# The recurrence over chunks of 64 tokens, in 32x32 and 64x64 matmul tiles, on eight cores

## The edit

The chunk of the algorithm is now 64 tokens, two to a step of 128, so there are no products between the two halves of a step and no 128x128 inverse. The matrices of a head's two chunks and of two heads lie in quadrants of 64x64 with the two kinds of keys in opposite partition halves; every matmul but the gates' addresses a tile of 64x64 or 32x32 of the array. VectorE's 15 rounds of substitution are gone: the inverse is built from 1x1 upward in five levels to 32x32, by masked copies, 32x32 transposes on VectorE and 32x32 matmuls, and one more pair of products joins 32 to 64. Masks follow the running product over 64 tokens, without centring. The state is a 64x64 matrix per head without the cross-head parts, and it is carried on twice in a step. GpSimd keeps the key gates and, for reversed streams, one copy of the values. The pipeline is now four steps deep: gates of v+3, low levels of v+2, high levels of v+1, solve and state of v. In each iteration the products that turn the keys to tokens (`tokens`) are issued ahead of the next step's gate products (`gates`), which use the same PSUM banks.

The core of the diff (lines taken out are in the listing above; of the lines put in, the copies out of PSUM on ScalarE, the setup of masks and the orders of the other engines are left out):

```diff
-BLOCK = 16
-LEVELS = range(4, 6)
+HALF = 32
+LEVELS = range(5)
+CHUNK = 64
+GROUPS = 2 * PAIRS
...
+    joint = [part(f"joint{j}") for j in LEVELS]
+    turned = [part(f"turned{j}") for j in LEVELS]
...
+        def gates(self, v):
+            pe = self.eng
+            pe.wait_ge(wda_done, v + 1)
+            for e in range(2):
+                wait(pe, masked[e], v)
+                if v and emits(v - 1):
+                    pe.wait_ge(seen_done[e], v - EMIT)
+            wait(pe, tok_done, 2 * v)
+            for m in range(2):
+                for p in range(PAIRS):
+                    out = front[m][:].rearrange("p c u t -> p (c u t)")[:, p * P:(p + 1) * P]
+                    last = nc.tensor.matmul(out, keep.up[:, m, p * P:(p + 1) * P], wda[:, m, :], start=True, stop=True)
+            last.then_inc(gate_mm, 1)
+        def products(self, query, v, done):
+            for p, c in both:
+                for e in range(2):
+                    for kind in (B, K):
+                        last = nc.tensor.matmul(front[e][rows_of(e ^ kind), c, p, :], bk[v % 2][rows_of(e), p, c, kind, :],
+                                                query[rows_of(e), p, span(c)], start=True, stop=True)
+                    if p == PAIRS - 1 and c == 1:
+                        last.then_inc(done[e], 1)
...
+        def tokens(self, v):
+            pe = self.eng
+            for e in range(2):
+                pe.wait_ge(masked[e], v + 1)
+                if emits(v):
+                    pe.wait_ge(seen_done[e], v - EMIT + 1)
+            for p, c in both:
+                for e in range(2):
+                    for kind in (B, K):
+                        last = nc.tensor.matmul(front[e][rows_of(e ^ kind), c, p, :], bk[v % 2][rows_of(e), p, c, kind, :],
+                                                keep.ident[rows_of(e), rows_of(e)], start=True, stop=True)
+            last.then_inc(tok_mm, 1)
+        def values(self, v):
+            pe = self.eng
+            wait(pe, vals_done, v)
+            if STREAMS[v][1]:
+                pe.wait_ge(back_done, sum(reverse for _, reverse in STREAMS[:v + 1]))
+            for p, c in both:
+                for e in range(2):
+                    at = (back[:, p] if STREAMS[v][1] else seg(rk, T_V + p, v))[rows_of(e), span(c)]
+                    last = nc.tensor.matmul(side_ps[rows_of(1 - e), c, p, :], at, keep.ident[rows_of(e), rows_of(e)],
                                             start=True, stop=True)
+            last.then_inc(vals_mm, 1)
+        def joints(self, v, j, bank, x, done):
+            for p, c in both:
+                for g in range(4):
+                    e, at = g // 2, g % 2 * HALF
+                    here = near[v % 3][e][quarter(g), c, p, at:at + HALF]
+                    rhs = keep.ident[quarter(g), quarter(g)] if x is None else x[quarter(g), c * PAIRS + p, :]
+                    last = nc.tensor.matmul(bank[quarter(g), c * PAIRS + p, :], here, rhs, start=True, stop=True)
+            last.then_inc(done, 1)
+        def inverses(self, j, bank, y, done):
+            for p, c in both:
+                for g in range(4):
+                    i = c * PAIRS + p
+                    last = nc.tensor.matmul(bank[quarter(g), i, :], joint[j][quarter(g), i, :], y[quarter(g), i, :],
+                                            start=True, stop=True)
+            last.then_inc(done, 1)
+        def low_q(self, v, j):
             pe = self.eng
+            if j == 0:
+                for e in range(2):
+                    pe.wait_ge(masked[e], v + 1)
+                wait(pe, low_y_done, 2 * v)
+                self.joints(v, 0, low_ps, None, low_q_mm)
+            elif j == 1:
+                pe.wait_ge(low_q_done, 3 * v + 1)
+                self.joints(v, 1, low_ps, joint[0], low_q_mm)
+            else:
+                pe.wait_ge(low_x_done, 3 * v + 2)
+                self.joints(v, 2, low_ps, turned[1], low_q_mm)
+        def low_y(self, v, j):
             pe = self.eng
+            pe.wait_ge(low_q_done, 3 * v + j + 1)
+            pe.wait_ge(low_x_done, 3 * v + 1) if j == 1 else pe.wait_ge(low_y_done, 2 * v + 1)
+            self.inverses(j, low_ps, turned[0] if j == 1 else inverse[1], low_y_mm)
+        def high_q(self, v, j):
             pe = self.eng
+            wait(pe, full_done, 2 * v)
+            pe.wait_ge(low_x_done, 3 * v + 3) if j == 3 else pe.wait_ge(high_x_done, 2 * v + 1)
+            self.joints(v, j, high_ps, turned[j - 1], high_q_mm)
+        def high_y(self, v, j):
             pe = self.eng
+            pe.wait_ge(high_q_done, 2 * v + j - 2)
+            pe.wait_ge(low_y_done, 2 * v + 2) if j == 3 else pe.wait_ge(high_y_done, 2 * v + 1)
+            self.inverses(j, high_ps, inverse[j - 1], high_y_mm)
+        def corner(self, v):
+            pe = self.eng
+            pe.wait_ge(high_x_done, 2 * v + 2)
+            pe.wait_ge(full_done, 2 * v + 1)
+            for p, c in both:
+                i = c * PAIRS + p
+                for e in range(2):
+                    top, low = quarter(2 * e), quarter(2 * e + 1)
+                    last = nc.tensor.matmul(high_ps[low, i, :], near[v % 3][e][top, c, p, HALF:CHUNK], turned[4][top, i, :],
+                                            start=True, stop=True)
+            last.then_inc(corner_mm, 1)
+        def full(self, v):
+            pe = self.eng
+            pe.wait_ge(corner_done, v + 1)
+            for p, c in both:
+                i = c * PAIRS + p
+                for e in range(2):
+                    top, low = quarter(2 * e), quarter(2 * e + 1)
+                    nc.tensor.matmul(high_ps[top, i, :], corner[low, i, :], inverse[4][low, i, :], start=True, stop=True)
+                    last = nc.tensor.matmul(high_ps[low, i, :], keep.ident[low, low], inverse[4][low, i, :], start=True, stop=True)
+            last.then_inc(full_mm, 1)
+        def from_values(self, v, c):
+            pe = self.eng
+            wait(pe, p_done, 2 * v + c)
+            for e in range(2):
+                pe.wait_ge(masked[e], v + 1)
+            pe.wait_ge(vals_done, v + 1)
+            if v == 0:
+                pe.wait_ge(side_done, 2)
             for p in range(PAIRS):
+                for e in range(2):
+                    rows = rows_of(1 - e)
+                    last = nc.tensor.matmul(sum_ps[rows_of(e), 0, p, :], near[v % 3][e][rows, c, p, :], vals[v % 3][rows, c, p, :],
+                                            start=p == 0, stop=False, skip_group_check=True)
+            last.then_inc(mv_mm, 1)
+        def from_state(self, v, c):
             pe = self.eng
+            pe.wait_ge(state_in, 2 * v + c + 1)
+            pe.wait_ge(mv_mm, 2 * v + c + 1)
             for p in range(PAIRS):
                 for e in range(2):
+                    rows = rows_of(e)
+                    last = nc.tensor.matmul(sum_ps[rows, 0, p, :], ar[v % 4][rows, p, span(c)], state[rows, NOW, p, :],
                                             start=False, stop=True, skip_group_check=True)
             last.then_inc(p_mm, 1)
+        def keys_values(self, v, c):
             pe = self.eng
+            if goes_on(v, c):
+                pe.wait_ge(tok_done, 2 * v + 2)
+                for p in range(PAIRS):
+                    for e in range(2):
+                        rows = rows_of(1 - e)
+                        last = nc.tensor.matmul(end_ps[rows_of(e), 0, p, :], tok[v % 3][e][rows, c, p, :], vals[v % 3][rows, c, p, :],
+                                                start=p == 0, stop=False, skip_group_check=True)
+                last.then_inc(kv_mm, 1)
+            if emits(v):
+                pe.wait_ge(vals_done, STEPS)
+                wait(pe, y_done, 2 * (v - EMIT) + c)
+                for e in range(2):
+                    pe.wait_ge(seen_done[e], v - EMIT + 1)
+                for p in range(PAIRS):
+                    for e in range(2):
+                        rows = rows_of(1 - e)
+                        last = nc.tensor.matmul(side_ps[rows_of(e), 0, p, :], vals[v % 3][rows, c, p, :], seen[v % 2][e][rows, c, p, :],
+                                                start=p == 0, stop=False, skip_group_check=True)
+                last.then_inc(seen_v_mm, 1)
+        def solve(self, v, c):
+            pe = self.eng
+            pe.wait_ge(p_done, 2 * v + c + 1)
+            pe.wait_ge(full_done, 2 * v + 2)
             for p in range(PAIRS):
                 for e in range(2):
+                    rows = rows_of(e)
+                    last = nc.tensor.matmul(solve_ps[rows, 0, p, :], full[v % 2][rows, c, p, :], p1[rows, p, :], start=True, stop=True)
             last.then_inc(u_mm, 1)
...
+        def ends(self, v, c):
             pe = self.eng
+            q = 2 * v + c
+            pe.wait_ge(u_done, q + 1)
+            if goes_on(v, c):
+                pe.wait_ge(kv_mm, ends_before(v, c) + 1)
                 for p in range(PAIRS):
```

(228 more changed lines are left out.)

622 lines of the change are left out of this document (159 added, 463 removed).

## The computation

```python
def wkv_scan(state0, r, decay, k, v, kk, a, reverse, emit):
    def step(S, inp):
        r_t, w_t, k_t, v_t, kk_t, a_t = inp
        s_kk = jnp.einsum('bhvk,bhk->bhv', S, kk_t)
        S = S * w_t[:, :, None, :] - s_kk[..., None] * (kk_t * a_t)[:, :, None, :] + v_t[..., None] * k_t[:, :, None, :]
        y = jnp.einsum('bhvk,bhk->bhv', S, r_t) if emit else None
        return S, y
    S, ys = lax.scan(step, state0, xs, reverse=reverse)

logw = -jax.nn.softplus(-(w0[d] + jnp.tanh(wd) @ w_up[d])) - 0.5
decay = jnp.exp(-jnp.exp(logw))
a = jax.nn.sigmoid(a0[d] + ad @ a_up[d])
k_d = k * (1 + (a - 1) * k_a)
```

## Baseline

| | |
|---|---|
| median of 2 runs | 1047.83 us (1034.43 to 1061.22) |
| the profiled execution, its own time | 1031.07 us |
| its span (slowest core, core 3) | 1029.3 us |
| PE busy | 880.9 us, 5508 instructions |
| PEld busy | 696.6 us |
| DVE busy | 585.7 us, 1295 instructions |
| ACT busy | 313.1 us |
| POOL busy | 308.2 us |

### One profiled run, no edit

One profiled execution on the slowest core, in us unless ns is written; L12 is line 12 of the kernel. 1 busy time (PEld: TensorE's weight loads), 2 busy tenths in 40 slices (PEclk: granted clock), 3 DMA queues, 4 the chain that ended last, 5 costly groups with the idle time before them and its releaser, 6 DMA issues. The chain is left out here.

```text
span 1029.3 us, 14183 instructions; the slowest of 8 cores (1017.0 to 1029.3 us)
## 1 busy us (share of the span) xinstructions
PE 880.9 (86%) x5508; PEld 696.6 (68%) x5508; DVE 585.7 (57%) x1295; ACT 313.1 (30%) x585; POOL 308.2 (30%) x305
## 2 busy tenths in 40 slices
PE   6958999999786598778877797779989998989996
PEld 1346878888645587778867787768864445768953
DVE  1484477111148879999999999998504502342222
ACT  3442222010022243344434443444424223440001
POOL 5033110110065454556455554564102030000000
PEclk9979999999887788889988998899977899998899
DMA  9801101112242000000000003000006746104840
GB/s 290 287 22 41 41 22 41 41 37 96 67 164 62 1 1 2 1 1 2 2 1 1 1 2 103 1 1 2 2 1 214 212 204 239 48 1 147 304 184 21
DMA packets 16871, 74.78 MB, mean 73 GB/s; under 512 B 1826, under 2 KB 2082, under 8 KB 14500
## 3 DMA queue, kind: packets, MB, share of 16 engines
q1 hardware_dynamic: 16372, 71.90, 21.2%
q10 hardware_dynamic: 432, 1.97, 0.6%
HBM read 71.37 MB, written 2.49 MB: 72 GB/s over the span
## 5 line engine op out<-in xcount | busy, mean ns | idle before, releaser
L725 PE MATMUL turned_ps<-xt,wp 128*128 128x128 f32 x208 | 45.0, 404 | 65.4 <-DVE wp L950 65.4
L940 DVE TENSOR_TENSOR row<-row,block 128x8 f32<-128x8 f32 (+14 forms) x195 | 89.5, 459 | 6.7
L380 PE MATMUL in_ps<-h_hi,in_hi 128*128 128x512 f32 (+1 forms) x312 | 80.1, 365 | 9.1 <-ACT h_hi L504 9.1
L725 PEld LDWEIGHTS turned_ps<-xt,wp 128*128 128x128 f32 x208 | 41.7, 306 | 67.2 <-DVE wp L950 67.1
L457 POOL TENSOR_TENSOR in_lo<-in_raw,in_hi 128x1024 fp32r<-128x1024 f32 x13 | 32.0, 2464 | 174.7 <-ACT in_hi L477 174.7
L380 PE MATMUL in_ps<-h_lo,in_hi 128*128 128x512 f32 (+1 forms) x312 | 79.1, 362 | 3.5 <-POOL h_lo L463 1.7
L380 PE MATMUL in_ps<-h_hi,in_lo 128*128 128x512 f32 (+1 forms) x312 | 78.9, 362 | 0.0
L942 DVE TENSOR_TENSOR x_block<-x_block,row 128x8 f32<-128x8 f32 (+14 forms) x195 | 72.5, 372 | 6.7
L802 ACT ACTIVATE th<-front_ps,half_bias 128x128 f32<-128x128 f32 x104 | 28.3, 382 | 125.8 <-PE front_ps L658 125.8
L380 PEld LDWEIGHTS in_ps<-h_hi,in_hi 128*128 128x128 f32 x312 | 52.7, 190 | 19.6 <-ACT h_hi L504 10.4
L1013 POOL TENSOR_TENSOR x1t<-x_block,block_mask 128x512 f32<-128x512 f32 x26 | 37.7, 1469 | 91.2 <-DVEq L945 91.2
(11 more groups left out here) (286 smaller groups left out, 1841.0 us busy)
## 6 DMA issues: line engine op xcount, KB each, us to landing
rk<-w_in_dram SPq DMA_DIRECT2D x22, 512.0 KB, 6.0
wm<-wm_dram SPq DMA_DIRECT2D x8, 1024.0 KB, 19.7
in_raw<-w_in_dram SPq DMA_DIRECT2D x16, 512.0 KB, 4.4
rk<-w_merge_dram SPq DMA_DIRECT2D x3, 2048.0 KB, 10.1
gate_raw<-w_merge_dram SPq DMA_DIRECT2D x3, 2048.0 KB, 12.4
br_w<-w_merge_dram SPq DMA_DIRECT2D x6, 1024.0 KB, 13.3
x_in<-x_dram SPq DMA_DIRECT2D x10, 512.0 KB, 22.6
po_w<-w_out_dram SPq DMA_DIRECT2D x1, 4096.0 KB, 15.2
```

The source lines that it names most:

```text
L380: last = nc.tensor.matmul(out_ps[:, b, a:e], w[:, b, k * P:(k + 1) * P], h[:, k, a:e], start=k == 0 and w is w_hi and h is hi, stop=k == K ...
L725: last = nc.tensor.matmul(turned_ps[s][:, p, :], wp[:, p, :], xt_now[:, p, :], start=True, stop=True)
L940: link(nc.vector.tensor_tensor(row[:, :, j + 1:], row[:, :, j + 1:], block[:, :, j:j + 1].broadcast_to([P, HEADS, BLOCK - 1 - j]), ALU.mult))
```

## A guess before measuring

TensorE was to bound the kernel at 30 us a step: 13 x (32.3 - 30) = 30 us less, about 10 more from lighter emitting steps net of the extra filling iteration, 1048 - 40 = 1008 us; 8 times in 10 between 935 and 1095.

## Measured

Run time went down by 4.1%.

The kernel after takes 990.04 us (median of 11 runs, 987.3 to 1008.24); the kernel before, run beside it, 1034.61 us. The ratio is 0.9585, 95% interval 0.9562 to 0.9607: faster by 4.2%, some 43 us. Some executions of either kernel fall into a slower state, and the ratio leaves those out. The profiled execution has a span of 987.1 us on its slowest core.

The account below looks back on a forecast made before the run.

Parts of the forecast that it names:

- VectorE sets the pace before: Recurrence of the kernel before: VectorE, busy 93 of each 100 us, sets the pace of a 32.3 us step.
- VectorE at 15 to 18 us a step after: Recurrence after: VectorE falls to 15 to 18 us a step without the 16 us substitution, so it no longer binds.
- 34 ns for a 32x32 record without overlap, and half of it with overlap: TensorE's small matmuls: 34 ns per 32x32 record, cost halving with width; full overlap on different array rows halves the time.
- 24 us of array and 6 us of handovers a step: TensorE's step after: 24 us of matmuls with full overlap plus 6 us for some 25 groups' handovers, 30 us.
- 13 x 2.3 us from the steps: Recurrence: 13 steps fall from 32.3 to 30 us each, 30 us less in all.
- 10 us from lighter emitting steps: Emitting steps: lighter work saves about 10 us more, with the extra filling iteration already counted against it.
- the longer fill: Start of the recurrence: an extra iteration fills the pipeline; its cost is counted within the 10 us, without its own size.
- 46 us a step if tiles don't overlap or if short matmuls have a floor of 60 ns: TensorE's step, slower case: 46 us, adding 180 us, 1225 us in all; slower of any kind had chance 0.28.
- 35 us at half of the overlap: TensorE's step with half of the tile overlap: 35 us a step, about 1085 us in all; no chance of its own.

## Afterwards

### Why the prediction was right, and where it missed

The prediction said 1008 us, 40 us less than the 1047.83 us it had for the kernel before, because VectorE would no longer bind and small tiles on different rows of the array would overlap. The measured time is 990.04 us, 4.2% or 43 us less than the kernel before at 1034.61 us; 13 of the 18 us by which 1008 is too high come from that base. The main cause of the outcome: before, VectorE's 15 rounds of substitution set the pace, and TensorE stood still for 5.5 us of every 32 behind them; with 12 of the rounds left out of the old kernel its time fell by 8%. The new kernel takes them out whole and pays with four times as many matmuls, which cost less than they look only because tiles overlap (with the same matmuls in an order without overlap the kernel was 3.8% slower than before). Then a part of the gain is given back: TensorE's instructions don't arrive fast enough, and it is idle for 8.1 of 31.3 us a step. With 288 of a step's 504 matmuls merged in pairs, the columns they move unchanged (the product is then another one), the ratio to before fell from 0.959 to 0.854. A step lost 9.1 us by it: 4.3 of idle time, 1.3 because the merged groups themselves are shorter, and 3.5 more of busy time, 1.7 of it from gate products at full instead of half clock.

Point by point:

- *VectorE sets the pace before.* Right. It was busy for 93 of 100 us, and TensorE's one large wait was for its masked copy, 5.5 us a step. With 3 of 15 rounds kept, a step took 25.2 us instead of 32.3, with TensorE busy for 98 of 100 us.
- *VectorE at 15 to 18 us a step after.* Slightly high: 175.95 us over 13 steps are 13.5 us. A masked copy of 256 elements took 444 ns where half of 723 was taken, a 32x32 transpose 427 to 445 ns.
- *34 ns for a 32x32 record without overlap, and half of it with overlap.* The first is between the two that were measured with eight in a row on one tile: 27 ns at full clock, 44 ns at half. The second, 17 ns, was too dear: 9.6 ns at full clock when four tiles are used in turn, 2.8 times as fast as one tile.
- *24 us of array and 6 us of handovers a step.* The sum came near (31.3 us a step in the steady part), the second term was the wrong thing. TensorE is busy 23.2 us a step and idle 8.1, but handovers between engines are 1.5 us in 200. That 23.2 lies so near to 24 is luck in part: the 576 records of the nine groups of 32x32 products were reckoned at 9.8 us and cost 5.5 at 9.6 ns, while the gate products took 3.7 us at half clock instead of 2.0; the rest of the difference was not taken apart. The idle time is the supply of instructions: gaps of about 1.5 us inside groups, each ending 1.4 us behind a 16 KB packet of the instruction queue, eight packets a step. About 127 matmul records come with a packet; at 9.6 ns they are used up in 1.2 us, while from the start of a packet to the end of the gap 2.5 us pass in the median. When the records of these groups took 27 to 44 ns each (eight in a row on one tile), no core stood idle for more than 6.1 of 200 us with the same number of packets a step. Why the next packet isn't on its way earlier, no run shows.
- *Not in the prediction: the clock.* The granted clock in the recurrence fell from 0.87 to 0.79, that is, more of the time at 1.2 GHz instead of 2.4. In this kernel it fell behind stretches with gaps: in the windows below 450 to 456 us holds 253 records and 2.1 us of idle time at full clock, and the next 6 us are at half; the gate products there take 3.7 us, where at full clock they take 2.0. But gaps are not needed for it: with the 32x32 matmuls eight in a row on one tile, TensorE was busy for 99 of 100 us and the clock was 0.67. So it is open how much of the lower clock comes from the gaps and how much from the small tiles themselves. The kernel with merged matmuls had the clock at 0.87 and 18.4 us busy a step.

```profile
450.00:456.00 6.00, 3.86 (x253) 3.50 (x254) 1.74 (x4) 1.47 (x3) 0.00 (x0) 1.00 0.02 5
456.00:462.00 6.00, 4.72 (x58) 4.43 (x58) 0.44 (x1) 0.28 (x2) 0.00 (x0) 0.51 0.01 3
```

(Windows of the kernel after: us, then busy us and records of PE, PEld, DVE, ACT, POOL, the granted clock, DMA share, GB/s.)

- *13 x 2.3 us from the steps, 10 us from lighter emitting steps, the longer fill counted against them.* The total was right, the parts were not. From the first product with the state to the last step's first, 389.2 us (365.1 to 754.3) became 371.3 (349.0 to 720.3): 17.9 us, not 30. The rest up to the last output copied went from 19.4 to 9.8 us: 9.6 us. The fill of the pipeline, from the first gate product to the first product with the state, was to be longer by an iteration and became shorter, 82.4 to 67.5 us: 14.9 us. So the last two, which were to give 10 us together, gave 24.5, and that made up for the 12 that the steps fell short: the total is luck in part. That the fill is shorter because an iteration without the substitution and without a running state is short was not tested.

Before, the products that carry the state forward, L966, one for each step (13 in all; duration min/median/max ns, first and last start):

```profile
L966 DVE TENSOR_TENSOR z<-state,decay x13: 677/691/693, 365.1 to 754.3; 128x512 f32<-128x512 f32 x13
```

- *46 us a step if tiles don't overlap or if short matmuls have a floor of 60 ns, 35 us at half of the overlap.* The 46 us hold for the first alone. A floor of 60 ns for the 32x32 records would give 672 x 60 + 320 x 67 + 16 x 124 ns = 64 us, and the 6 us of handovers that were added to the 24 are missing in both. With the nine groups of 32x32 products put one tile after the other, and the 64x64 tiles still in turn, a step took 37.6 us (core 6).
- *The order of keys and gate products* shows no part in the result: with the gate products first the ratio to before was 0.960 (0.953 to 0.967) instead of 0.959.

On overlap, the Trainium skill, page "TensorE: Matmul & The Clock Gate", section "Part 3: Packing small matmuls", says that a weight load overlaps with matmuls in flight only when it goes to other rows of the array; 9.6 against 27 ns a record agrees. The same page's floor of about 25 ns from start to start of matmuls, in "Back-to-back issue gap", fits the 27 ns on one tile, but not four tiles in turn, where 64 records took 0.61 us. On supply, the Trainium skill's page "Runtime: NRT & Kernel Launch", section "Instruction fetch mechanics", says that instructions are refilled in blocks of 16 KiB, 256 instructions, which agrees with the packets here, and that crossing a block is mostly hidden; in this kernel it was not, with 51.9 us of 200 idle, and the measurement decides.

### What to carry to other kernels

Before a product is split into small tiles, count the instructions as well as the columns: here small tiles in turn over four row groups ran at 9.6 ns a record, faster than blocks of 256 instructions came in, and fewer matmuls with more columns each, which took a tenth off the time, were worth far more than the one change in the order of engines that was tried, which took off nothing that could be measured. (Merging needs neighbours that share a weight; here they don't, so it is a measure of the cost and no remedy.) An idle time that the profile puts down to "issue" in the middle of a group of like matmuls should be set beside the packets of the instruction queue. And neighbours in the program should use different rows of the array: the loop with the tile innermost was worth 8% here, part of which may be the clock.

### What the runs showed of the hardware

- Sixty-four 32x32 float32 records (32 matmuls) take 0.61 us at full clock when four tiles on different rows are used in turn, and 1.74 us when eight in a row use the same tile (9.6 and 27 ns a record; 44 ns at half clock). The outputs of the four tiles went into one PSUM tile, each to its own partitions, in both.
- From the start of a 16 KB instruction packet to the first matmul behind a gap, 2.5 us pass in the median of 38 gaps in 200 us, and 2.3 to 2.8 in eight of ten. A packet's instructions last 1.2 us at 9.6 ns a record, and TensorE stood still for 1.5 us in the median gap.
- The granted clock in steady windows was 0.90 with one 5.5 us wait a step, 0.78 to 0.80 with some six gaps of 1.4 us a step, 1.00 with neither (the old kernel with fewer rounds of substitution), and 0.65 to 0.67 with hardly a gap but with the 32x32 matmuls eight in a row on one tile. It falls after idle time, and it also falls without any; what it follows in the last case no run isolates.
